# Ending an output projection with the other row tile, and feeding half of the next products early

## The chip, the cores and the metric

One core of one Trainium2 chip runs the whole program. The metric is the device time of one execution in microseconds (us), the median of several runs. TensorE multiplies and writes to PSUM (8 banks of 512 f32 columns on 128 partitions), VectorE and ScalarE do the elementwise work, GpSimd (POOL) the powers and broadcasts, SyncE (SP) issues the DMAs that bring the weights from HBM.

## The reference, cut to what matters

Two layers run on 256 tokens of 1024 features. Each has a mixer (gated convolution and latent attention) and a mixture of experts, and both are modulated by vectors that are computed from c.

```python
for l in range(2):
    mod = silu(c) @ w_ada[l] + b_ada[l]               # 6 vectors of 1024
    sh1, sc1, gt1, sh2, sc2, gt2 = split(mod, 6)
    h = rmsnorm(x, g_mix[l]) * (1 + sc1) + sh1
    x = x + gt1 * mixer(h, ...)                       # ends with merged @ w_o[l]
    h = rmsnorm(x, g_ffn[l]) * (1 + sc2) + sh2
    x = x + gt2 * moe(h, ...)

# in moe: scores of 16 experts, a choice of 2, the experts' products, and a shared expert
    shared = (silu(h @ w_s_gate) * (h @ w_s_up)) @ w_s_down      # 1024 x 256, 1024 x 256, 256 x 1024
```

## The kernel before, in words

The tokens are two tiles of 128 rows, 0 and 1. Weights come through a ring of five slots of 2 MB (`ring`). A list `chunks`, built once, fixes the order in which SP asks for them; each entry names the event that frees its slot, and SP waits for that of the entry five places back before it issues an entry. SP handles the list strictly in order. One further load, the first half of the first experts' gate and up weights, goes to another buffer ("early") ahead of the entry `EARLY_BEFORE(l)`, which is the first half of w_o; it waits until the last head's queries and keys have been turned.

The change concerns the stretch from the output projection to the gathers of the experts' tokens:

- Projection. `WO_GROUPS` cuts merged @ w_o into five groups (tile, first column, width, PSUM bank): two halves of 512 columns for tile 1, and 512, 256 and 256 columns for tile 0, in the order 1, 0, 1, 0, 0. TensorE runs them at L2058. A group of 512 columns is 16 instructions, as every f32 product here is two passes.
- VectorE follows with `add_gated(n)` (two instructions, L1409 and L1410): gate times product, added to the residual x. ScalarE squares what was added (`square_mixed`, L775), VectorE makes the mean (`mean_square`, `more_mean_square`), POOL takes the power -1/2 (L700), VectorE norms the tile in two halves (`norm_tile`, L1145), TensorE turns it (`turn_x`, eight transposes, L1746) into banks 3 to 6, and ScalarE and VectorE modulate it from there into hT (`modulate_half`, L798 and L1176; each instruction takes one block of 128 features, both tiles).
- In layer 0, VectorE also scales the next layer's first modulation rows in this stretch (`scale_rows(s3, ...)`, eight instructions of 128x2048 at L1346 and L1348, two for each of four chunks ("ada", 3, 0 to 3)), placed by hand between the additions. TensorE sums their columns (`ada_reduce`) and turns them (`ada_turn`).
- Then the router's products on hT (L2077), the shared expert's gate in two blocks and its up part in two (`shared_block`, 16 instructions on 256 columns each, L2085), between them the turn of the scores (L2093), the choice on VectorE (L1453 to L1489), the ranks (L2104 to L2108), the list of experts in their places (L1528), for which SP waits before it asks for the further experts, and the gathers (L2118), low parts of the tokens first, into banks `FIRST_BANKS`.

An engine executes its instructions in the order in which they are written; semaphores (`signal`) order the engines among each other.

Of the kernel before, what the change touches and what calls it, by code (L numbers as in the profile page):

```python
# [28 lines left out]
ACT = mybir.ActivationFunctionType  # L29
# [6 lines left out]
P = 128  # L36
EPS = 1e-6
ROPE_THETA = 10000.0
BANK = 512
# [19 lines left out]
def trunk(nc, x, c, positions, w_ada, b_ada, g_mix, g_ffn, w_in, conv_w, g_q_a, w_uq, g_kv_a, w_ukv,  # L59
# [44 lines left out]
    GATHER = ((0, 2), (2, 5), (5, PASSES))  # L104
    FIRST_BANKS = (6, 7, 0, 1, 2, 3, 5, 6)

    WO_GROUPS = ((1, 0, BANK, 2), (0, 0, BANK, 0), (1, BANK, BANK, 3), (0, BANK, BANK // 2, 1),
                 (0, BANK + BANK // 2, BANK // 2, 0))  # L110
# [10 lines left out]
    with ExitStack() as ctx:  # L121
# [210 lines left out]
        xn_ready = signal("x_normed", 4 * T)  # L332
        xnT_ready = signal("x_turned", 8)
        hT_act = signal("hT_blocks_by_scalar", 2)
        hT_dve = signal("hT_blocks_by_vector", 2)
# [182 lines left out]
        for l in range(L):  # L518
            if l:
                in_chunk(l, "lat", o_lat, LAT, lat_psum(l, T))  # L520
                in_chunk(l, "cc", o_cc, CW, unit_psum(l, 3))
                in_chunk(l, "cx", o_cx, CW, unit_psum(l, 4))
            in_chunk(l, "cb", o_cb, CW, unit_psum(l, 6))
            chunk(("conv", l), [(NB, 0, 0, w_conv_out[l].rearrange("(c p) n -> p c n", p=P))], unit_psum(l, 10))

            in_chunk(l, "ga0", o_ga, BANK, unit_psum(l, 12))
            ada_chunks(3 * l + 1, [0])
            in_chunk(l, "ga1", o_ga + BANK, BANK, unit_psum(l, 14))
            ada_chunks(3 * l + 1, [1, 2])
            in_chunk(l, "gb0", o_gb, BANK, unit_psum(l, 16))  # L530
            ada_chunks(3 * l + 1, [3])
            ada_chunks(3 * l + 2, [0])
            in_chunk(l, "gb1", o_gb + BANK, BANK, unit_psum(l, 18))
            ada_chunks(3 * l + 2, [1, 2])
            chunk(("attn", l), [(NB, 0, 0, w_attn_out[l].rearrange("(c p) n -> p c n", p=P))], unit_psum(l, UNITS))
            ada_chunks(3 * l + 2, [3])
            for i in range(2):
                chunk((f"wo{i}", l), [(C, 0, 0, w_o[l, :, i * BANK:(i + 1) * BANK].rearrange("(c p) n -> p c n", p=P))],
                      mix_psum(l, 2 + 3 * i))
                if l + 1 < L:  # L540
                    ada_chunks(3 * l + 3, range(i, 1 + 3 * i))
            chunk(("shared", l), [(2 * C, g * C + 4 * h, 0, feature_rows(w[l], h))
                                  for g, w in enumerate((w_s_gate, w_s_up)) for h in range(2)], s_up_psum(l))
            for i in range(STEPS + 1):
                if i < STEPS:
                    gate_up_chunks(l, i)
                if i:
                    down_chunks(l, i - 1)
# [183 lines left out]
        def _(act):  # L732
# [52 lines left out]
            def square_mixed(l):  # L785

                for n, (row, first, width, _) in enumerate(WO_GROUPS):
                    act.wait_ge(*mix_added(l, n + 1))
                    square(row, first, width, first // (BANK // 2) // 2 + (n == 4)).then_inc(mix_squares.sem, 1)

            def modulate_half(l, which):

                act.wait_ge(*gain_ready(l, which + 1))
                for b in range(2):
                    act.wait_ge(*xnT_ready(l, 4 * which + b + 1))
                    for k in range(2):
                        q = 2 * b + k
                        ins = nc.scalar.activation(hT[:, q, :], psum[:, 3 + b, k * S:(k + 1) * S], ACT.Identity,  # L798
                                                   bias=sh_of(l, which)[:, q:q + 1],
                                                   scale=gain[:, l % 2, which, q:q + 1])  # L800
                    ins.then_inc(hT_act.sem, 1)
# [46 lines left out]
            for l in range(L):  # L848
# [122 lines left out]
                if l + 1 < L:  # L971
                    mod_columns(3 * l + 3, 7)
                act.wait_ge(*s_gate_psum(l))
                nc.scalar.activation(s_tanh.rearrange("p c s -> p (c s)"), psum[:, 4, :], ACT.Tanh, scale=0.5) \
                    .then_inc(s_tanh_ready.sem, 1)
# [81 lines left out]
        def _(ve):  # L1057
# [112 lines left out]
            def modulate_half(l, which):  # L1170

                for b in range(2, 4):
                    ve.wait_ge(*xnT_ready(l, 4 * which + b + 1))
                    for k in range(2):
                        q = 2 * b + k
                        ins = nc.vector.tensor_scalar(hT[:, q, :], psum[:, 3 + b, k * S:(k + 1) * S],  # L1176
                                                      gain[:, l % 2, which, q:q + 1], sh_of(l, which)[:, q:q + 1],
                                                      ALU.mult, ALU.add)
                    ins.then_inc(hT_dve.sem, 1)
# [51 lines left out]
            for l in range(L):  # L1231
# [191 lines left out]
                if more:  # L1423
                    scale_rows(s3, 4, 5, 6)
                add_gated(2)
                if more:
                    scale_rows(s3, 7)
                ve.wait_ge(*mix_squares(l, 2))
                link(mean_square(mean_sq[:, 0:T], sumsq[:, :, 0], D))
                ve.wait_ge(*mix_squares(l, 3))  # L1430
                more_mean_square(1, 1).then_inc(ms_ready.sem, 1)
                gains(s2)
                add_gated(3)
                norm_tile(l, 6, 1)
                ve.wait_ge(*mix_squares(l, 4))
# [70 lines left out]
                def slots_chosen(dst, slots, a, b):  # L1506
# [26 lines left out]
                link(nc.vector.scalar_tensor_tensor(out=flat_act, in0=s_tanh.rearrange("p c s -> p (c s)"), scalar=1.0,  # L1533
                                                    in1=psum[:, 4, :], op0=ALU.add, op1=ALU.mult))
                nc.vector.scalar_tensor_tensor(out=flat_act, in0=flat_act, scalar=0.5, in1=psum[:, 5, :],
# [208 lines left out]
        def _(pe):  # L1744
# [22 lines left out]
            def turn_x(l, which, tiles=range(T)):  # L1767

                for t in tiles:
                    for b in range(4):  # L1770
# [3 lines left out]
                        for k in range(2):  # L1774
                            q, bank = (2 * b + k, 3 + b) if l or which else FIRST_TURNED[2 * b + k]
                            ins = turn(psum[:, bank, k * S + t * P:k * S + (t + 1) * P], xn[:, t, q * P:(q + 1) * P])
                        if t == (0 if which else T - 1):
                            ins.then_inc(xnT_ready.sem, 1)
# [127 lines left out]
            for l in range(L):  # L1906
# [139 lines left out]
                for n, (t, first, width, bank) in enumerate(WO_GROUPS):  # L2046
                    half = first // BANK
                    if n in (0, 2):
                        pe.wait_ge(*loaded((f"wo{half}", l)))
                        w = slot((f"wo{half}", l), C)  # L2050
                    if n == 4:
                        pe.wait_ge(*mix_added(l, 2))
                    at = first % BANK
# [10 lines left out]

                pe.wait_ge(*mod_ready(0, 3 * l + 2))
                turn_x(l, 1, [1])
                if l + 1 < L:
                    ada_reduce(3 * l + 3, 7)
                turn_x(l, 1, [0])

# [8 lines left out]
                ins.then_inc(router_psum.sem, 1)  # L2079
                pe.wait_ge(*loaded(("shared", l)))  # L2080
                w = slot(("shared", l), 2 * C)

                def shared_block(m, bank, sig=None):
                    for q in range(C):
                        ins = nc.tensor.matmul(psum[:, bank, (m % FC) * S:(m % FC + 1) * S], w[:, m // FC * C + q, m % FC * P:(m % FC + 1) * P],  # L2085
                                               hT[:, q, :], start=q == 0, stop=q == C - 1)
                    if sig:
                        ins.then_inc(sig.sem, 1)

                shared_block(0, 4)  # L2090
                pe.wait_ge(*router_copied(l))
# [4 lines left out]
                if l + 1 < L:  # L2096
                    ada_turn(3 * l + 3, 7)
                shared_block(1, 4, s_gate_psum)
                shared_block(2, 5)

                pe.wait_ge(*chosen(l))
                if l + 1 < L:
# [6 lines left out]
                    .then_inc(rank_psum.sem, 1)  # L2109
                shared_block(3, 5, s_up_psum)  # L2110

# [12 lines left out]
                pe.wait_ge(*low_ready(l))  # L2124
                for n in range(6):
                    gather_part(n, FIRST_BANKS[n], x_low, True, False)
                for n in range(C):
                    if n == 0:
                        pe.wait_ge(*high_ready(l, 1))
                    elif n == C // 2:  # L2130
                        pe.wait_ge(*high_ready(l, 2))
                    elif n == 6:
                        pe.wait_ge(*s_act_ready(l))
                    elif n == 7:
                        pe.wait_ge(*hE_act(l, 1))
                    if n >= 6:
                        gather_part(n, FIRST_BANKS[n], x_low, True, False)
                    gather_part(n, FIRST_BANKS[n], x_high, False, True).then_inc(gather_psum.sem, 1)

# [214 lines left out]
```

## Time and profile before

| | us |
|---|---|
| median of 3 runs | 745.84 (745.21 to 749.52) |
| profiled execution, its time | 749.88 |
| profiled execution, its span | 747.8 |
| TensorE busy | 685.5 |
| VectorE busy | 367.3 |

The chain of waits follows the program back from its last instruction, at each step to what released it. Where it names an engine and a line, that work set the end; where it names a DMA, an engine waited for data. Durations and places in the text are from this one execution, in us from the start of its span. The busy time of TensorE is modelled at the ends of instructions, so the distance of the starts in a row of equal instructions is used as the cost of one.

### The profile page before, as it was taken

The numbers are of one execution on the slowest core, as the hardware profiler recorded it, in microseconds if no ns is written. First come the engines' busy times: TensorE is split into PE (matmuls) and PEld (weight loads), VectorE is DVE, ScalarE is ACT, GpSimd is POOL, SyncE is SP. The second block draws the span as 40 slices with busy tenths as digits, with TensorE's granted clock in tenths as the row PEclk, the third lists the DMA queues.
The fourth block names the chain that finished last, engine by engine and source line by source line (L and its number), as shares of the span: only waits on it lengthen the run. The fifth ranks groups of instructions, "written<-read, shape, count | busy, mean of one in ns | idle before, by whom it ended". The sixth has DMA issues, their size and how long they took to land.

```text
span 747.8 us, 8833 instructions
## 1 busy us (share of the span) xinstructions
PE 685.5 (92%) x3258; PEld 457.7 (61%) x3258; DVE 367.3 (49%) x733; ACT 150.4 (20%) x355; POOL 36.4 (5%) x35
## 2 busy tenths in 40 slices
PE   1999998999997999989779999899999989997985
PEld 0667787888745864434346878788875667442432
DVE  2202255757677674264261032757664367514625
ACT  1202242222001142111131112123210113301111
POOL 1000030001010000000000001200200000000000
PEclk9999999999998999999989999899999999999999
DMA  8999342689979768999999252366899425799994
GB/s 269 374 340 400 117 161 78 251 343 398 363 307 389 283 226 284 401 403 391 390 346 394 69 183 113 112 225 259 354 346 407 155 111 188 246 397 399 396 390 179
DMA packets 81605, 213.79 MB, mean 286 GB/s; under 512 B 7374, under 2 KB 16660, under 8 KB 76440
## 3 DMA queue, kind: packets, MB, share of 16 engines
q1 hardware_dynamic: 78432, 211.57, 75.6%
q10 hardware_dynamic: 3128, 1.63, 0.9%
q8 instruction: 27, 0.44, 0.2%
q14 instruction: 18, 0.15, 0.1%
HBM read 212.13 MB, written 1.05 MB: 285 GB/s over the span
## 4 chain that ended last, share of the span: by engine, by line
PE 70%; DMA 9%; DVE 8%; SPq 7%; issue 2%; ACT 2%; POOL 0%; DVEq 0%; POOLq 0%; ACTq 0%
PE psum L1794 24%; PE psum L2203 9%; SPq L626 7%; PE psum L2058 6%; DMA ring<-in_w_e_up 5%; PE psum L1746 4%; PE psum L1870 4%; PE psum L2085 4%; PE psum L2118 4%; PE psum L2232 3%; DMA ring<-in_w_ada 3%; PE psum L2019 2%; PE psum L1915 2%; PE psum L2245 2%; PE psum L1855 1%
## 5 line engine op out<-in xcount | busy, mean ns | idle before, releaser
L1794 PE MATMUL psum<-hT,ring 128*128 128x256 f32 x768 | 172.0, 382 | 0.0
L1794 PEld LDWEIGHTS psum<-hT,ring 128*128 128x128 f32 x768 | 147.5, 192 | 21.3 <-issue 0.8
L2203 PE MATMUL psum<-ring,work 128*32 128x512 f32 (+2 forms) x480 | 94.9, 603 | 13.8 <-DMA ring<-in_w_e_up 13.8
L2203 PEld LDWEIGHTS psum<-ring,work 128*32 128x32 f32 (+2 forms) x480 | 31.4, 131 | 74.3 <-issue 64.3
L1746 PE MATMUL psum<-ident,work 128*128 128x128 f32 (+3 forms) x266 | 43.1, 296 | 21.8 <-DVE work L1145 9.6
L1746 PEld LDWEIGHTS psum<-ident,work 128*128 128x128 f32 (+3 forms) x266 | 32.5, 149 | 42.8 <-issue 19.6
L1794 PE MATMUL psum<-work,ring 128*128 128x256 f32 x256 | 56.2, 380 | 1.9 <-DVE work L1332 1.1
L2058 PE MATMUL psum<-ring,work 128*128 128x512 f32 (+1 forms) x160 | 55.9, 508 | 0.0
L1794 PEld LDWEIGHTS psum<-work,ring 128*128 128x128 f32 x256 | 48.4, 190 | 10.1 <-DVE work L1332 2.0
L2232 PE MATMUL psum<-ring,work 128*32 128x512 f32 (+2 forms) x256 | 51.5, 597 | 2.5 <-DMA ring<-in_w_e_down 1.2
L1348 DVE SCALAR_TENSOR_TENSOR work<-ring,c_act,work 128x2048 f32<-128x2048 f32 x21 | 49.6, 2361 | 2.9 <-DMA ring<-in_w_ada 2.6
L1673 DVE SCALAR_TENSOR_TENSOR w_lat<-psum,slot_weight,gate_rows 128x512 f32<-128x512 f32 x28 | 21.0, 749 | 51.1 <-PE psum L2232 51.1
L2058 PEld LDWEIGHTS psum<-ring,work 128*128 128x128 f32 x160 | 30.1, 190 | 25.2 <-issue 23.7
L700 POOL TENSOR_TENSOR rstd<-mean_sq,minus_half 128x1 f32<-128x1 f32 (+2 forms) x14 | 21.0, 1503 | 374.8 <-DVE mean_sq L1128 202.3
L1011 ACT ACTIVATE y_high<-w_lat 128x512 fp32r<-128x512 f32 x28 | 17.7, 631 | 91.8 <-DVE w_lat L1679 91.8
L1642 DVE SCALAR_TENSOR_TENSOR work<-work,psum 128x256 f32<-128x256 f32 x14 | 5.9, 419 | 61.2 <-ACT work L1016 61.2
L2232 PEld LDWEIGHTS psum<-ring,work 128*32 128x32 f32 (+2 forms) x256 | 16.2, 129 | 30.0 <-issue 25.7
L1348 DVE SCALAR_TENSOR_TENSOR w_lat<-ring,c_act,w_lat 128x2048 f32<-128x2048 f32 x14 | 33.1, 2367 | 0.2
L1870 PE MATMUL psum<-hT,ring 128*128 128x256 f32 x128 | 29.9, 384 | 0.5 <-ACT hT L822 0.5
L2085 PE MATMUL psum<-hT,ring 128*128 128x256 f32 x128 | 29.0, 383 | 0.0
L1870 PEld LDWEIGHTS psum<-hT,ring 128*128 128x128 f32 x128 | 23.8, 190 | 7.0 <-issue 3.5
L2245 PE MATMUL psum<-y_high,combT 128*128 128x512 f32 x56 | 24.7, 442 | 2.1 <-DVE y_low L1684 2.1
(245 smaller groups left out, 750.4 us busy)
## 6 DMA issues: line engine op xcount, KB each, us to landing
ring<-in_w_ada SPq DMA_DIRECT2D x20, 2048.0 KB, 8.7
ring<-in_w_in SPq DMA_DIRECT2D x12, 2048.0 KB, 11.3
ring<-in_w_e_down SPq DMA_DIRECT2D x16, 1024.0 KB, 12.8
ring<-in_w_e_gate SPq DMA_DIRECT2D x64, 256.0 KB, 6.6
ring<-in_w_e_up SPq DMA_DIRECT2D x64, 256.0 KB, 7.4
ring<-in_w_e_down SPq DMA_DIRECT2D x32, 512.0 KB, 11.5
ring<-in_w_e_gate SPq DMA_DIRECT2D x28, 512.0 KB, 9.8
ring<-in_w_e_up SPq DMA_DIRECT2D x28, 512.0 KB, 10.5
```

Source lines behind the costliest of these rows:

```text
L626: sp.dma_start(dst, src).then_inc(signalled.sem, 16)
L700: gp.tensor_tensor(rstd[:, at], mean_sq[:, at], minus_half[:, at], ALU.pow) \
L1348: ins = nc.vector.scalar_tensor_tensor(out=acc, in0=w[:, k, :], scalar=c_act[:, q, 0:1], in1=acc, op0=ALU.mult, op1=ALU.add)
L1746: return nc.tensor.transpose(dst, src, ident[0:src.shape[0], 0:src.shape[0]])
L1794: ins = nc.tensor.matmul(psum[:, b, m * S:(m + 1) * S], w[:, q, a + m * P:a + (m + 1) * P], src[:, q, :], start=q == 0, stop=q == k - 1)
L1870: ins = nc.tensor.matmul(psum[:, FIRST_BANK[n], m * S:(m + 1) * S], w[:, k, a + m * P:a + (m + 1) * P], hT[:, q, :], start=q == 0 and m == ...
L2058: ins = nc.tensor.matmul(psum[:, bank, 0:width], merged[:, q, t * P:(t + 1) * P], w[:, q, at:at + width], start=q == 0, stop=q == C - 1)
L2085: ins = nc.tensor.matmul(psum[:, bank, (m % FC) * S:(m % FC + 1) * S], w[:, m // FC * C + q, m % FC * P:(m % FC + 1) * P], hT[:, q, :], st ...
L2118: ins = nc.tensor.matmul(psum[:, bank, 0:at.stop - at.start], part_x[:, t, q * P:(q + 1) * P], onehot[:, t, at], start=start and t == 0, s ...
L2203: ins = nc.tensor.matmul(psum[k * width:(k + 1) * width, 4 + i % 2, :] .rearrange("p (g n) -> p g n", g=2), hE[:, q, i * P + k * width:i * ...
L2232: ins = nc.tensor.matmul(psum[k * width:(k + 1) * width, 7 - half, :], aT[:, q, k * width:(k + 1) * width], w[:, k * FC + q, :], start=q = ...
L2245: ins = nc.tensor.matmul(psum[:, 2 * t + half, :], combT[:, i, t * P:(t + 1) * P], part_y[:, half * BANK:(half + 1) * BANK], start=False, ...
```

## The change

The projection runs both halves of tile 1 first and then tile 0's three groups. Tile 1's norm is made while tile 0's groups run; TensorE turns it ahead of the last group. ScalarE alone modulates it, in eight instructions of 128 columns, placed in its program behind the square of the third group. When the projection has ended, TensorE waits for the shared expert's weights and runs tile 1's half of the gate blocks 0 and 1 (128 columns each, in bank 2 instead of 4), with `ada_reduce` between them, and then turns tile 0. `modulate_half` does tile 0 alone here, the router follows on both tiles, and of the gate blocks only tile 0's halves are left. VectorE's scalings are placed anew between the additions, and the gains are made earlier. Bank 2 moves one place back in `FIRST_BANKS`, so five low gathers instead of six go ahead of the high ones. In the list of chunks the first modulation chunk of the next layer goes ahead of w_o, and the other three behind both halves.

```diff
-    FIRST_BANKS = (6, 7, 0, 1, 2, 3, 5, 6)
+    FIRST_BANKS = (6, 7, 0, 1, 3, 2, 5, 6)
-    WO_GROUPS = ((1, 0, BANK, 2), (0, 0, BANK, 0), (1, BANK, BANK, 3), (0, BANK, BANK // 2, 1),
+    WO_GROUPS = ((1, 0, BANK, 2), (1, BANK, BANK, 3), (0, 0, BANK, 0), (0, BANK, BANK // 2, 1),
                  (0, BANK + BANK // 2, BANK // 2, 0))
...
             ada_chunks(3 * l + 2, [3])
+            if l + 1 < L:
+                ada_chunks(3 * l + 3, [0])
             for i in range(2):
                 chunk((f"wo{i}", l), [...],
-                      mix_psum(l, 2 + 3 * i))
-                if l + 1 < L:
-                    ada_chunks(3 * l + 3, range(i, 1 + 3 * i))
+                      mix_psum(l, 3 + 2 * i))
+            if l + 1 < L:
+                ada_chunks(3 * l + 3, range(1, 4))
...
                     square(row, first, width, first // (BANK // 2) // 2 + (n == 4)).then_inc(mix_squares.sem, 1)
+                    if n == 2:
+                        act.wait_ge(*gain_ready(l, 2))
+                        for q in range(C):
+                            if q % 2 == 0:
+                                act.wait_ge(*xnT_first(l, q // 2 + 1))
+                            a = q % 2 * S + P
+                            ins = nc.scalar.activation(hT[:, q, P:2 * P], psum[:, 3 + q // 2, a:a + P], ACT.Identity,
+                                                       bias=sh_of(l, 1)[:, q:q + 1], scale=gain[:, l % 2, 1, q:q + 1])
+                        ins.then_inc(hT_first.sem, 1)
...
             def modulate_half(l, which):
+                at = slice(0, P if which else S)
...
-                        ins = nc.vector.tensor_scalar(hT[:, q, :], psum[:, 3 + b, k * S:(k + 1) * S],
+                        ins = nc.vector.tensor_scalar(hT[:, q, at], psum[:, 3 + b, k * S:k * S + at.stop],
...
                 add_gated(1)
                 if more:
-                    scale_rows(s3, 4, 5, 6)
+                    scale_rows(s3, 4)
+                gains(s2)
+                ve.wait_ge(*mix_squares(l, 1))
+                link(mean_square(mean_sq[:, 1:2], sumsq[:, 1, 0:1], D))
+                ve.wait_ge(*mix_squares(l, 2))
+                more_mean_square(1, 1).then_inc(ms_ready.sem, 1)
+                if more:
+                    scale_rows(s3, 5)
+                norm_tile(l, 6, 1)
                 add_gated(2)
                 if more:
+                    scale_rows(s3, 6)
+                add_gated(3)
+                ve.wait_ge(*mix_squares(l, 3))
+                link(mean_square(mean_sq[:, 0:1], sumsq[:, 0, 0:1], D))
+                if more:
                     scale_rows(s3, 7)
-                ve.wait_ge(*mix_squares(l, 2))
-                link(mean_square(mean_sq[:, 0:T], sumsq[:, :, 0], D))
-                ve.wait_ge(*mix_squares(l, 3))
-                more_mean_square(1, 1).then_inc(ms_ready.sem, 1)
-                gains(s2)
-                add_gated(3)
-                norm_tile(l, 6, 1)
                 ve.wait_ge(*mix_squares(l, 4))
                 link(more_mean_square(0, 1))
                 add_gated(4)
...
                     if n == 4:
-                        pe.wait_ge(*mix_added(l, 2))
+                        pe.wait_ge(*mod_ready(0, 3 * l + 2))
+                        turn_x(l, 1, [1])
+                        pe.wait_ge(*mix_added(l, 3))
...
-                pe.wait_ge(*mod_ready(0, 3 * l + 2))
-                turn_x(l, 1, [1])
+                pe.wait_ge(*loaded(("shared", l)))
+                w_shared = slot(("shared", l), 2 * C)
+                def shared_block(m, bank, at=slice(0, S), sig=None):
...
+                pe.wait_ge(*hT_first(l))
+                shared_block(0, 2, slice(P, S))
                 if l + 1 < L:
                     ada_reduce(3 * l + 3, 7)
+                shared_block(1, 2, slice(P, S))
                 turn_x(l, 1, [0])
...
-                shared_block(0, 4)
+                shared_block(0, 2, slice(0, P))
...
-                shared_block(1, 4, s_gate_psum)
+                shared_block(1, 2, slice(0, P), s_gate_psum)
                 shared_block(2, 5)
...
-                for n in range(6):
+                for n in range(5):
                     gather_part(n, FIRST_BANKS[n], x_low, True, False)
```

## Rows read from the trace of the kernel before

**Rows 1.** The page: its span, and its chain's shares by engine.
```profile
span 747.8 us, 8833 instructions
...
PE 70%; DMA 9%; DVE 8%; SPq 7%; issue 2%; ACT 2%; POOL 0%; DVEq 0%; POOLq 0%; ACTq 0%
```
**Rows 2.** Chain of waits in layer 0: start us, length us, what.
```profile
204.96 7.06 PE psum L2058 x16
...
219.39 8.68 DMA ring<-in_w_ada
...
228.16 2.36 DVE work L1348
...
230.54 0.70 DVE work L1409
...
236.91 0.44 DVE work L1409
...
239.99 1.97 PE psum L1746 x8
...
244.57 3.65 PE psum L2085 x16
...
259.63 3.79 PE psum L2118 x32
```
**Rows 3.** Timeline of TensorE, layer 0: start, length, engine, line, out<-in, count.
```profile
212.33 20.81 PE L2058 MATMUL psum<-ring,work 128*128 128x512 f32 x64
```
**Rows 4.** Chain of waits in layer 1.
```profile
576.19 20.66 PE psum L2058 x64
...
600.37 0.45 PE psum L1746 x2
...
604.03 3.65 PE psum L2085 x16
...
615.15 3.56 PE psum L2085 x16
```
**Rows 5.** Stretches, TensorE alone: length, busy (count), granted clock, DMA share, GB/s.
```profile
238.00:238.50 0.50, 0.50 (x8) 0.50 0.97 393
```
**Rows 6.** Chain of waits: one-column products, and turns, each with its weights.
```profile
21.30 0.80 PE psum L1841 x8
...
175.46 1.34 PE psum L1746 x12
```
**Rows 7.** Timeline of VectorE, layer 1, from the split of tokens to the list.
```profile
604.52 2.29 DVE L1448 TENSOR_TENSOR x_low<-work 128x2048 fp32r<-128x2048 f32 x1
...
608.30 0.18 DVE L1453 TENSOR_SCALAR work<-work 128x32 f32<-128x32 f32 x1 [1.49 <-ACT work L969]
...
612.73 0.18 DVE L1484 CAST sel_b<-work 128x32 bf16<-128x32 f32 x1
...
618.20 0.17 DVE L1528 CAST place_i<-place_expert 128x16 int32<-128x16 f32 x1
```
**Rows 8.** Timelines of ScalarE and VectorE, layer 1: modulation of both tiles.
```profile
600.91 1.93 ACT L798 ACTIVATE hT<-psum,mod_cols,gain 128x256 f32<-128x256 f32 x4 [2.54 <-PE psum L1746]
...
601.45 1.90 DVE L1176 TENSOR_SCALAR hT<-psum,gain,mod_cols 128x256 f32<-128x256 f32 x4 [0.53 <-PE psum L1746]
```
**Rows 9.** Timeline of SP's DMA issues, layer 0.
```profile
176.84 0.34 SPq L626 DMA_DIRECT2D work<-in_w_e_gate  x1
...
187.12 0.38 SPq L626 DMA_DIRECT2D ring<-in_w_o  x1
...
192.11 0.37 SPq L626 DMA_DIRECT2D ring<-in_w_o  x1
```
**Rows 10.** DMA issues near 187.1, near 192.1, from 583: KB, us to landing.
```profile
ring<-in_w_o SPq DMA_DIRECT2D x1, 2048.0 KB, 9.0
...
ring<-in_w_o SPq DMA_DIRECT2D x1, 2048.0 KB, 14.3
...
ring<-in_w_e_up SPq DMA_DIRECT2D x2, 512.0 KB, 5.3
```

## What I predict, and why

> **What bounds the kernel.** I read the page first: the profiled execution has a span of 747.8 us and took 749.88 us, 4.0 us over the median of 745.84, so the sum below is a difference and is carried to the median as it stands. TensorE carries 70% of the chain of waits [rows 1]. Then I read the chain through the stretch that the change touches, in both layers. In layer 0 the output projection starts at 204.96, but from 219.39 the chain leaves TensorE: the last modulation chunk is asked for only when the second group of the projection has ended, it lands 8.68 us later, and VectorE, which needs it ahead of the third residual addition, runs late until the last addition at 236.91 [rows 2]. TensorE's last projection product had ended at 233.14 (212.33 + 20.81) [rows 3]; tile 0 is turned at 239.99, 6.85 us later. In layer 1 there is no modulation work; the projection ends at 596.85 and tile 0 is turned at 600.37, 3.52 us later, which is only the latency of addition, square, power and norm [rows 4]. From there to the gathers the chain is TensorE in both layers: 259.63 - 239.99 = 19.64 us in layer 0, 618.71 (615.15 + 3.56) - 600.37 = 18.34 us in layer 1. The clock explains most of the difference: in layer 0 it stands at half (1.2 GHz) at 238.0, after TensorE had stood idle for some 3 us from 233.1 [rows 5]. Call T the start of turning tile 0 and R the end of the router's products (244.57 and 604.03); everything after R (ranks, the list of experts that SP waits for, the gathers) hangs on it.
>
> **After R: the shared gate's halves.** A block is 16 instructions on 256 columns, 3.56 to 3.65 us. The change leaves 16 on 128 columns after R in blocks 0 and 1. No row shows a product of this form on 128 columns. Below, it cannot beat the bare weight load, 0.80/8 = 0.10 us [rows 6]; above, it is the whole 0.228 (3.65/16) if nothing is saved. The nearest row is the turns, same 128x128 f32 weights, same 128 columns, each with its own load: 1.34/12 = 0.112 [rows 6]. I take 0.112: 1.8 us a half block, 3.5 us saved in each layer. Three other things could take TensorE's place:
> - VectorE masks and splits the tokens until R + 2.8 (604.52 + 2.29) and then needs 4.6 us from the scores to the choice (608.3 to 612.9) [rows 7]. The choice comes at R + 7.4 or 7.5. TensorE gets there at R + 1.8 + 0.35 + 1.8 + 3.5 = R + 7.45 in layer 1 and 0.5 later in layer 0 (turn of the modulation row). So it is 0.1 at most.
> - From the ranks to the expert list VectorE takes 3.2 us (615.15 to 618.37) [rows 4, 7]; it now ends near R + 11.35 instead of R + 14.34. SP's expert loads wait for that, so their start moves along, by 3.0 us from R on.
> - Bank 2 is held by the shared gate until it is used, so ten low gathers instead of twelve precede the first high one: 0.12 us each (3.79/32) [rows 2]; they still cover ScalarE's copy of the high part up to 0.2 us.
>
> Old R to gathers is 15.06 (layer 0) and 14.67 (layer 1), new 11.6 and 11.15: -3.45 and -3.5.
>
> **T to R.** The modulation of tile 0 now has 128 columns. The old one takes 0.48 us an instruction on ScalarE and VectorE (1.93/4, 1.90/4) [rows 8]; a half costs between 0.24 and 0.48, I take 0.33. Layer 1's old 3.66 us (604.03 - 600.37) falls by four such instructions on VectorE, 0.6: 3.1. Layer 0's 4.58 falls to the same 3.1, if the clock stays up.
>
> **Layer 1 before T.** Tile 1's turn (8 instructions, 0.9 to 1.0 us) moves from behind the projection to before its last group, so the projection ends 0.95 later, at 597.8. Then 2 x 1.8 us of tile 1's gate products: T = 601.4. The norm is ready at 597.8 + 3.52 = 601.3, so they just fill the wait. ScalarE's eight modulations of tile 1 (8 x 0.33 = 2.6 us from about 593.7) end at 596.3, under the last group; without that cover they would delay TensorE's wait for them one for one, and the square of group 4, which is queued behind them, and with it VectorE's last addition. T is 1.0 later, R 0.45 later, the gathers 3.05 earlier. **Layer 1: -3.05.** The slot of w_o's half 0 comes free one group later, and with it an expert chunk that is used only after the gathers; POOL's power for tile 1 starts earlier, with nothing else queued there: both nothing.
>
> **Layer 0, the queue of SP.** The modulation chunk is now asked for ahead of w_o, when the gate units end (187.12). But the early expert load (2 MB in four DMAs, asked for at 176.84 before) is tied to the first half of w_o, and that stands one place later: SP now reaches it only behind the modulation chunk, so it goes out at 187.5 to 189.3 and lies ahead of w_o. The DMAs land in order, 2 MB each, (206.4 - 196.1)/2 = 5.15 us apart (187.12 + 9.0 and 192.11 + 14.3 for w_o's halves, with the modulation chunk between them) [rows 9, 10]; from an idle queue one takes 8.68 [rows 2]. New landings: modulation chunk 195.8, early 201.0, w_o half 0 at 206.1, half 1 at 211.3, the other three modulation chunks 216.4, 221.6, 226.7 (the last asked for near 209.6, since it now waits for the first one's scaling). So the projection starts 1.15 late, with bounds 0 (the queue 1.2 us faster) and 2.5 (slower by half a chunk), and VectorE gets the second chunk at 216.4.
> TensorE: groups end at 213.15, 220.5, 227.4, 230.85 (0.47 for the modulation turn), turn of tile 1, last group ends at 235.3. VectorE from 216.4: six scalings of 2.36, two additions of 1.4, one of 0.85 (2 x 0.70; half of it) [rows 2], norm 1.3, small ones 1.0, so the last addition starts at 216.4 + 14.15 + 3.65 + 2.3 = 236.5 against 236.91. It still sets when tile 0 is normed: 236.5 + 3.1 = 239.6.
> TensorE has three pieces ahead of T: two half blocks and the column sums of modulation (1.0 us, before under the idle time): 235.3 + 1.8 + 1.0 + 1.8 = 239.9 = T, against 239.99. It is filled now, so the clock should stay at full. It adds a wait for the shared weights, behind which all of TensorE is queued. They are asked for at 227.4 (before, right behind the chunk of 219.39; now w_o's half 0 must be free). They are four DMAs of 512 KB, issued within some 1.7 us; the later ones of such a four land 5.3 us after their issue from an idle queue [rows 10], one of 2 MB after 8.68: 234.4 to 236.1 against a need at 235.3. I take nothing and keep 0.8 for the range. R = 239.9 + 3.1 = 243.0, 1.55 earlier, and 3.45 after it. **Layer 0: -5.0.**
>
> **Sum**: -5.0 - 3.05 = -8.05, so 737.8 us by the median (741.8 in an execution like the profiled one). With w_o 2.5 us late, 0.8 for the shared weights and 0.12 us a product it is -5.5; with punctual w_o and 0.108 it is -9.5. Own range: 736.3 to 740.3.
>
> **Rivals.**
> - *The weight load is not hidden under 128 columns.* Each half block would cost load plus stream, 16 x (0.10 + 0.114, half of 0.228) = 3.4 us, nearly a whole one. Nothing is saved after R; T comes 3.1 us later in layer 1's gap and as much in layer 0's: R +3.5 and +1.6, in all +5.1, 750.9 us, the slower side. It decides from 0.17 us an instruction on, where the total is about zero. Against it: 0.112 for the turns, and 256 columns at 0.228 including their loads, where load plus stream would be above 0.3. The Trainium skill, "TensorE: Matmul & The Clock Gate", Part 3 (What overlaps and what doesn't), has weight loads overlapping running matmuls only for different row groups, which would make it this case; the turns' rows disagree. Chance 0.06.
> - *Layer 0 gives nothing.* If w_o lands 4 us late or more, since the early load goes ahead of it, VectorE and TensorE both shift, T is near 244, and the 3.45 pay for it: only layer 1's 3.05 is left, 742.8 us. For it: the chunk, the early load and w_o's first half are 6 MB in 19 us, which leaves the queue no pause. Against it: the order of landing is that of issue. Chance 0.16.
> - *The gain does not reach the end.* The experts' loads fill the queues later, and if their time started at a fixed point, layer 0's gain would go: 742.8 too. Against it: SP waits for the expert list, which moves along, and ring slots come free by TensorE. Chance 0.06.
> - *More.* With w_o punctual, products at 0.108 and a quicker router than priced, 735 to 736. Chance 0.06.
>
> **How the numbers follow.** The forecast has 0.62; for what I have not named on the slow side I leave 0.04. A change of under 1% (7.5 us, below 738.4) is about what a measurement of this kernel cannot tell from none. Seven tenths of the forecast's range and the last rival lie beyond it: 0.43 + 0.06 = 0.49 faster. The rest of the forecast, the two 742.8 and the weight load's 750.9 lie within: 0.19 + 0.16 + 0.06 + 0.06 = 0.47. The unnamed 0.04 lie beyond 753.3. The range goes from 735 up to the rivals at 742.8 and stops at 743.5.
>
> **What would show it.** Right: L2085 on 128 columns near 0.112 us apart, no idle time of TensorE between the projection and tile 0's turn, full clock there, 11.2 to 11.6 us from R to the first gather, first projection product near 206 in layer 0. Wrong: 0.17 or more a product; a wait of TensorE for the shared weights or for tile 1's modulation; w_o after 208; a later start of the expert loads than the gathers' shift explains.

## The result, and the profile after

The changed kernel took 740.21 us (737.78 to 743.91) against 746.42 (745.21 to 749.52) of the kernel before beside it: a ratio of 0.9907, 95% interval 0.9885 to 0.993. A second comparison, later, gave 0.9938 (0.9916 to 0.996). So it is faster, by 0.9% and 0.6%, some 5 to 7 us; 8.05 us were predicted.

The page of the changed kernel, where [rows 1] answer:

```profile
span 736.0 us, 8985 instructions
...
PE 680.1 (92%) x3322; PEld 455.6 (62%) x3322; DVE 366.8 (50%) x735; ACT 155.2 (21%) x371; POOL 38.4 (5%) x35
...
PE 69%; DMA 10%; DVE 8%; SPq 7%; issue 2%; ACT 2%; POOL 1%; DVEq 0%; ACTq 0%; POOLq 0%
```

The spans differ by 11.8 us, far more than the medians. A span should not be read alone: the stages say where the time went. First the chain of waits in layer 0 (start, length, what), beside [rows 2]; the column sums after which the projection may start end at 205.30 here (204.24 + 1.06, in the timeline below) and at 204.96 before.

```profile
204.75 18.77 DMA ring<-in_w_ada
...
223.55 2.36 DVE work L1363
...
226.64 2.58 POOL rstd L704
...
229.31 1.28 DVE work L1159 x2
...
237.79 0.44 DVE work L1424
...
240.88 0.45 PE psum L1767 x2
...
244.00 1.98 PE psum L2096 x16
...
252.17 3.56 PE psum L2096 x16
255.72 4.05 PE psum L2147 x32
```

From there to the first gather it is 255.72 - 205.30 = 50.42 us, 54.67 before (259.63 - 204.96): -4.25. The chain still goes through VectorE up to tile 0's turn (T, 240.88), but the router's products end at 244.00 (R), and 11.72 us later the gathers begin, 15.06 before.

The same view of layer 1, beside [rows 4]:

```profile
567.13 17.19 PE psum L2083 x48
...
592.22 0.44 PE psum L1767 x2
...
595.32 1.98 PE psum L2096 x16
...
603.10 3.56 PE psum L2096 x16
606.66 4.05 PE psum L2147 x32
```

From the projection's second group to the gathers: 39.53 us, 42.52 before (576.19 to 618.71): -2.99. The waits view lists none of TensorE here. Both layers together: -7.2 us.

The timeline of TensorE in layer 0 shows how the pieces lie (the last brackets: idle time before, and what ended it):

```profile
204.24 1.06 PE L1773 MATMUL psum<-w_lat,ones_f 128*32 128x512 f32 x8
206.66 7.13 PE L2083 MATMUL psum<-ring,work 128*128 128x512 f32 x16 [1.35 <-DMA ring<-in_w_o]
...
235.62 2.02 PE L2096 MATMUL psum<-hT,ring 128*128 128x128 f32 x16
237.61 1.06 PE L1773 MATMUL psum<-work,ones_f 128*32 128x512 f32 x8
238.61 2.05 PE L2096 MATMUL psum<-hT,ring 128*128 128x128 f32 x16
240.88 1.25 PE L1767 MATMUL psum<-ident,work 128*128 128x128 f32 x8 [0.22 <-DVE work L1159]
```

Tile 1's two half blocks and the column sums fill what was idle time, up to 0.22 us. TensorE's stretches of 2 us there (length, busy, granted clock, DMA share, GB/s) show full clock, where [rows 5] have 0.50:

```profile
236.00:238.00 2.00, 2.00 (x19) 1.00 1.03 393
238.00:240.00 2.00, 2.00 (x20) 1.00 0.95 354
```

**Where the rest of the span came from.** The table is worked out from the chains and TensorE's timelines. The stretches are: from the end of the column sums to layer 0's gathers; from there to layer 1's second projection group; from there to layer 1's gathers; from there to the end. The first and third hold all that the change rearranges. The table leaves out the start, up to the end of the column sums: 204.55 to 208.00 us in the ten profiles, in no order that follows the edits.

```
kernel                              to gathers 0   middle   to gathers 1   to the end
before                                    54.67    316.56          42.52        129.1
changed                                   50.42    311.41          39.53        129.3
changed, again                            50.92    310.71          39.54        130.7
whole gate blocks, layer 0                54.84    311.3           39.54        130.9
whole gate blocks, both layers            54.70    310.8           43.88        130.8
old order of chunks                       54.69    311.0           39.54        131.4
early load first                          48.28    310.48          39.53        131.7
VectorE's other order                     50.06    312.05          39.55        129.4
both of these                             48.28    310.10          39.54        130.6
tile 1 turned late                        53.33    311.8           42.46        131.1
```

The middle is 310.1 to 312.1 us in all nine profiles but that of the kernel before, also in the three variants that take as long as it by their ratios (whole gate blocks in both layers, old order of chunks, tile 1 turned late). So the 5 us that it is longer there don't come from the change. The traces show most of them. In layer 1's attention TensorE waits 1.8 and 0.7 us in all ten profiles; behind that the granted clock stays at 1.00 in nine of them, and in the profile of the kernel before it is 0.50. The same 32 products in the chain of the kernel before, and in that of whole gate blocks in both layers:

```profile
483.35 8.68 PE psum L1794 x32
```

```profile
481.57 6.92 PE psum L1817 x32
```

With the short instructions ahead of them this makes 3.1 us. Another 1.3 to 1.8 are a wait for an expert's weights, 3.77 us in the kernel before and 1.9 to 2.5 in eight of the others (0.7 in one). The profiled execution of the kernel before, with 749.88 us, lies 3.5 over its median, and that of the change, with 737.78, 2.4 under its own; how often the kernel before meets the half clock there is not known, since it was profiled once. Without the middle and the end, the stages give -7.2 and, in the second comparison, -6.7 us; the two ratios give -6.9 and -4.6.

### The profile page after: what moved, and what is told of

Same layout as the page of the kernel before. It is cut to its first block, busy times and chain, and to the rows that moved or that the text cites. A ratio compares the mean times of both kernels' runs of the same rounds, so it can differ in the third digit from the quotient of the medians.

```text
span 736.0 us, 8985 instructions
## 1 busy us (share of the span) xinstructions
PE 680.1 (92%) x3322; PEld 455.6 (62%) x3322; DVE 366.8 (50%) x735; ACT 155.2 (21%) x371; POOL 38.4 (5%) x35
## 4 chain that ended last, share of the span: by engine, by line
PE 69%; DMA 10%; DVE 8%; SPq 7%; issue 2%; ACT 2%; POOL 1%; DVEq 0%; ACTq 0%; POOLq 0%
PE psum L1817 25%; PE psum L2232 9%; SPq L630 6%; DMA ring<-in_w_e_up 4%; DMA ring<-in_w_ada 4%; PE psum L1893 4%; PE psum L2083 4%; PE psum L2147 4%; PE psum L1767 4%; PE psum L2096 3%; PE psum L2261 3%; PE psum L2042 2%; PE psum L1938 2%; DVE work L1363 2%; PE psum L2274 2%
## 5 line engine op out<-in xcount | busy, mean ns | idle before, releaser
L1817 PE MATMUL psum<-hT,ring 128*128 128x256 f32 x768 | 170.4, 380 | 0.0
L1817 PEld LDWEIGHTS psum<-hT,ring 128*128 128x128 f32 x768 | 146.3, 191 | 20.8 <-issue 0.8
L2232 PE MATMUL psum<-ring,work 128*32 128x512 f32 (+2 forms) x480 | 96.2, 614 | 11.9 <-DMA ring<-in_w_e_up 11.8
L1767 PE MATMUL psum<-ident,work 128*128 128x128 f32 (+3 forms) x266 | 40.5, 283 | 15.4 <-DVE work L1335 3.6
L1767 PEld LDWEIGHTS psum<-ident,work 128*128 128x128 f32 (+3 forms) x266 | 30.5, 141 | 35.2 <-issue 16.5
L704 POOL TENSOR_TENSOR rstd<-mean_sq,minus_half 128x1 f32<-128x1 f32 (+2 forms) x14 | 23.0, 1645 | 367.5 <-DVE mean_sq L1142 195.9
L1893 PE MATMUL psum<-hT,ring 128*128 128x256 f32 x128 | 29.9, 384 | 0.5 <-ACT hT L836 0.5
L2096 PE MATMUL psum<-hT,ring 128*128 128x128 f32 (+1 forms) x192 | 30.1, 313 | 0.0
L2096 PEld LDWEIGHTS psum<-hT,ring 128*128 128x128 f32 x192 | 26.6, 191 | 3.4 <-issue 1.7
L1893 PEld LDWEIGHTS psum<-hT,ring 128*128 128x128 f32 x128 | 23.8, 190 | 7.0 <-issue 3.5
```

Source lines behind the costliest of these rows:

```text
L704: gp.tensor_tensor(rstd[:, at], mean_sq[:, at], minus_half[:, at], ALU.pow) \
L1767: return nc.tensor.transpose(dst, src, ident[0:src.shape[0], 0:src.shape[0]])
L1817: ins = nc.tensor.matmul(psum[:, b, m * S:(m + 1) * S], w[:, q, a + m * P:a + (m + 1) * P], src[:, q, :], start=q == 0, stop=q == k - 1)
L1893: ins = nc.tensor.matmul(psum[:, FIRST_BANK[n], m * S:(m + 1) * S], w[:, k, a + m * P:a + (m + 1) * P], hT[:, q, :], start=q == 0 and m == ...
L2096: ins = nc.tensor.matmul(psum[:, bank, a + at.start:a + at.stop], w_shared[:, m // FC * C + q, m % FC * P:(m % FC + 1) * P], hT[:, q, at], ...
L2232: ins = nc.tensor.matmul(psum[k * width:(k + 1) * width, 4 + i % 2, :] .rearrange("p (g n) -> p g n", g=2), hE[:, q, i * P + k * width:i * ...
```

## The experiments

Some variants are two lines shorter ahead of the change, so their lines are numbered two lower (L2094 is L2096).

**The change again**, unaltered, as the base of the others.

> The changed kernel once more, beside the next three on one chip. Both theories: 0.9% under the kernel before, as measured, so about 0.991 of it. The stretch from the first gather of layer 0 to the start of layer 1's projection (303.9 us in the changed kernel's profile, 309.0 before) is not touched by the change: if its 5.1 us are chance, this run's value lies anywhere between or near these; if they belong to the change, it is 303.9 again within 1 us.

741.41 us against 746.74, ratio 0.9938 (0.9916 to 0.996). What TensorE waited for between 200 and 262 (in total, times, longest), here and below the waits view:

```profile
PE psum L2083 <- DMA ring<-in_w_o: 1.5, 1, 1.5
PE psum L2096 <- DMA ring<-in_w_s_up: 0.8, 1, 0.8
PE psum L2116 <- ACT hT L812: 0.4, 1, 0.4
```

In this execution T is set by the shared weights, 0.8 us late, and not by VectorE: three things, the weights, VectorE's norm and TensorE's own pieces, come within a microsecond of each other. Layer 0 gains 3.75 instead of 4.25. The stretch that the expectation asked about came back at 303.2 us (255.47 to 558.65), which by its own terms would give the 5.1 us to the change; the three variants named under the table, and the half clock shown there, speak against that.

**Whole gate blocks behind the router, in layer 0 or in both layers.** Tile 1 is still normed, turned and modulated early, but the gate's products run on 256 columns behind the router's, as before. This separates the new order from the half blocks.

```diff
-                shared_block(0, 2, slice(P, S))
+                if not (l == 0):
+                    shared_block(0, 2, slice(P, S))
...
-                shared_block(0, 2, slice(0, P))
+                shared_block(0, 2, slice(0, S if l == 0 else P))
```

Block 1 is edited alike; in the second kernel the condition holds for both layers.

> In layer 0 the two half blocks of tile 1 are left out of the gap and the gate blocks run whole behind the router's products, as before the change; layer 1 and all else as changed. Theory (the gain is the half blocks that fill TensorE's wait, and it is carried to the end): tile 0 is turned no earlier, since VectorE sets it (240.9), the router's end to the first gather is 15.1 us again instead of 11.7, and with an idle TensorE the clock may fall to half and cost up to 1 us more: 3.4 to 4.9 us slower than the changed kernel, 0.995 to 0.998 of the one before. Rival (layer 0's gain does not reach the end, as the experts' loads set the time): as the changed kernel, 0.991.

> The same in both layers: no half block in the gap, the gate blocks whole behind the router in layers 0 and 1, projection order, norm, modulation of tile 1 and chunk order as changed. Theory: layer 1 loses its 3.4 us as well and keeps the 0.9 us by which tile 1's turn delays the projection's end, so 7 to 9 us slower than the changed kernel: 1.000 to 1.003 of the kernel before, that is, the reordering by itself is worth nothing. Rival (the earlier norm and the order of the chunks carry a good part of the gain): 0.994 to 0.997.

In layer 0 alone: 744.33 us, 0.9978 (0.996 to 0.9997). In both: 748.16 us, 1.0015 (0.9995 to 1.0035). The gain goes with the half blocks, layer by layer: layer 0 gives back 3.9 to 4.4 us, layer 1 4.35. That the time of the whole follows layer 0's gathers (0.9938 to 0.9978, 2.9 us by the medians, for 3.9 in the stage) also shows that this gain is carried to the end. T does not come earlier without the half blocks: in layer 0 it comes 35.52 us after the column sums, against 35.58, so they lay wholly in a wait. That wait returns, and with it the half clock. The first kernel's timeline of TensorE, and a stretch of it:

```profile
240.36 1.06 PE L1773 MATMUL psum<-work,ones_f 128*32 128x512 f32 x8 [1.84 <-DVE work L1363]
243.52 1.26 PE L1767 MATMUL psum<-ident,work 128*128 128x128 f32 x8 [2.10 <-DVE work L1159]
```

```profile
245.00:247.00 2.00, 1.99 (x16) 0.50 1.00 408
```

The second kernel's layer 1, the same two views:

```profile
597.81 1.23 PE L1767 MATMUL psum<-ident,work 128*128 128x128 f32 x8 [3.63 <-DVE work L1159]
```

```profile
599.00:601.00 2.00, 1.86 (x17) 0.50 0.94 383
```

So the reordered projection without the half blocks is worth nothing in layer 0 and costs 1.36 us in layer 1 (43.88 against 42.52): tile 1's turn now precedes the last group, so T comes 0.97 us later, with 3.63 us of idle time ahead of it, and the first whole block behind the router, at the half clock, takes 4.01 us instead of 3.65.

**Tile 1 turned late.** The turn goes back behind the last group, the half blocks stay.

```diff
                     if n == 4:
-                        pe.wait_ge(*mod_ready(0, 3 * l + 2))
-                        turn_x(l, 1, [1])
                         pe.wait_ge(*mix_added(l, 3))
...
+                pe.wait_ge(*mod_ready(0, 3 * l + 2))
+                turn_x(l, 1, [1])
                 pe.wait_ge(*loaded(("shared", l)))
```

> The changed kernel with tile 1 turned behind the projection's last group, as before the change, instead of ahead of it. Theory (ScalarE's eight modulations, 2.9 us, are hidden only because the turn comes ahead of the last group, and the square of group 4, queued behind them, holds VectorE's last addition): TensorE waits 2.5 us for tile 1's modulation, tile 0's norm is ready some 3.3 us later, 2.5 to 3.3 us more in each layer: 5 to 6.6 us slower than the changed kernel, 0.998 to 1.001 of the one before. Rival (the turn's place only moves TensorE's 0.9 us about): as the changed kernel within 1 us.

746.79 us against 747.01, 1.0006 (0.999 to 1.0022): the whole gain is gone. The timeline of TensorE in both layers, and of ScalarE in layer 1:

```profile
238.92 2.02 PE L2096 MATMUL psum<-hT,ring 128*128 128x128 f32 x16 [2.49 <-ACT hT L800]
...
594.18 3.81 PE L2096 MATMUL psum<-hT,ring 128*128 128x128 f32 x32 [2.50 <-ACT hT L800]
```

```profile
591.13 2.91 ACT L800 ACTIVATE hT<-psum,mod_cols,gain 128x128 f32<-128x128 f32 x8 [5.01 <-PE psum L1767]
```

TensorE waits 2.5 us for the eight modulations, and 2.9 us per layer are lost (53.33 against 50.42, 42.46 against 39.53); of the stages' 7.2 us 1.4 are left, which the ratio doesn't show. This is the cover that the prediction named: the last group of the projection hides 2.9 us of ScalarE.

**The old order of chunks.** The modulation chunks go back among w_o's halves, with the rest of the change kept.

```diff
-            if l + 1 < L:
-                ada_chunks(3 * l + 3, [0])
             for i in range(2):
                 chunk((f"wo{i}", l), [...], mix_psum(l, 3 + 2 * i))
-            if l + 1 < L:
-                ada_chunks(3 * l + 3, range(1, 4))
+                if l + 1 < L:
+                    ada_chunks(3 * l + 3, range(i, 1 + 3 * i))
```

> The changed kernel with the chunks in the order from before the change: in layer 0 the first modulation chunk between w_o's halves and the early load at 177 us again; projection, norm, half blocks as changed. Theory (the chunk order is what lets the new projection order go on without VectorE waiting): no wait of TensorE for w_o, but the last modulation chunk waits for w_o's first half, which is now free only after the third group, some 21.4 us behind the projection's start, and lands 8.7 us later; VectorE then has two scalings and two additions ahead of tile 0's norm, so tile 0 is turned near 39 us behind the possible start of the projection instead of 35.6: 3 to 4 us slower than the changed kernel, 0.996 to 0.998 of the one before. Rival (the early load that now goes ahead of w_o costs as much as the order saves): as the changed kernel or faster, 0.990 or less.

745.77 us, 0.9996 (0.9974 to 1.0019); layer 0 takes 54.69, so its gain is gone, though w_o is punctual here; layer 1 keeps its own. By the stages 3.0 us should be left, by the ratio 0.3 are (between 1.9 faster and 1.4 slower); this was not settled. Timelines of TensorE, VectorE and SP:

```profile
240.47 3.44 PE L2094 MATMUL psum<-hT,ring 128*128 128x128 f32 x16 [4.75 <-DMA ring<-in_w_s_up]
```

```profile
235.33 2.35 DVE L1361 SCALAR_TENSOR_TENSOR work<-ring,c_act,work 128x2048 f32<-128x2048 f32 x1 [4.45 <-DMA ring<-in_w_ada]
```

```profile
205.70 22.63 SPq L628 DMA_DIRECT2D ring<-in_w_ada  x3
228.38 0.94 SPq L628 DMA_DIRECT2D ring<-in_w_s_gate  x2
```

The last chunk is issued only near 228.3: it takes the slot of w_o's first half, which the first and the third group use now, where before the first two did (219.39, [rows 2]). VectorE waits 4.45 us for it, and the shared weights, next in SP's list, land 4.75 us after TensorE wants them. It is the weights that set T (246.89), where the expectation had VectorE: its norm starts at 243.63. The new order of chunks is thus no extra but a condition of layer 0's gain.

**The early expert load first.** One line puts the early load back ahead of the modulation chunk.

```diff
-        EARLY_BEFORE = lambda l: ("wo0", l)
+        EARLY_BEFORE = lambda l: ("ada", 3 * l + 3, 0) if l + 1 < L else ("wo0", l)
```

> The changed kernel with the early expert load asked for ahead of the modulation chunk in layer 0, where it was before the change relative to the heads (when the last head's queries and keys are turned, near 177 us). Theory (the load in front of w_o made TensorE wait 1.35 us and VectorE 1.7 us): no wait for w_o, the modulation chunks 4 to 5 us earlier, TensorE then sets the turn of tile 0 at the projection's start + 33.9: 1.3 to 1.8 us faster than the changed kernel, 0.989 of the one before. Rival (VectorE's order sets it anyway): T no more than 0.3 us earlier, 0.991.

737.41 us, 0.987 (0.9848 to 0.9892), better than the change itself on the same chip (0.9938). SP's issues and TensorE's timeline of this kernel:

```profile
180.78 0.43 SPq L630 DMA_DIRECT2D work<-in_w_e_up  x1
189.73 0.38 SPq L630 DMA_DIRECT2D ring<-in_w_ada  x1
190.15 4.93 SPq L630 DMA_DIRECT2D ring<-in_w_o  x2
```

```profile
206.50 1.06 PE L1773 MATMUL psum<-w_lat,ones_f 128*32 128x512 f32 x8
207.49 7.13 PE L2083 MATMUL psum<-ring,work 128*128 128x512 f32 x16
...
241.21 1.04 PE L1767 MATMUL psum<-ident,work 128*128 128x128 f32 x8
```

TensorE goes from the column sums to T without a pause, 241.37 - 207.56 = 33.81 us (by the chain), where the change took 35.58 and 36.45. The gathers come at 48.28 instead of 50.42 and 50.92. So the displaced early load cost 2.1 to 2.6 us of layer 0's gain. (The medians of the two kernels, 741.41 and 737.41, differ by 4.0; the rest is not explained.)

**VectorE's other order, alone and with the early load first.** Tile 1's norm moves behind the third addition, and the scaling that stood ahead of it one place forward; POOL's power then runs beside an addition out of PSUM.

```diff
                 if more:
-                    scale_rows(s3, 4)
+                    scale_rows(s3, 4, 5)
                 gains(s2)
...
-                if more:
-                    scale_rows(s3, 5)
-                norm_tile(l, 6, 1)
                 add_gated(2)
+                norm_tile(l, 6, 1)
```

> The changed kernel with VectorE's scaling 5 ahead of tile 1's mean square and the third residual addition between mean square and norm, so that no scaling of 128x2048 from two SBUF tensors runs while POOL takes tile 1's power in layer 0. Theory (POOL is locked out for the length of the scaling: 2.56 us instead of 0.6): the power takes 0.6 to 1.2 us, VectorE's wait for it vanishes, its last addition starts 0.4 us earlier; the whole time moves by less than 0.5 us, since TensorE sets the turn of tile 0 as well. Rival (the power was long because POOL had been idle, or for what ran before on POOL): 2.56 us again.

> Early load ahead of the modulation chunk and the new order on VectorE together. Theory (with the early load out of the way TensorE alone sets layer 0 up to the turn of tile 0): 33.8 us from the projection's start to the turn as with the early load alone, 0.987 of the kernel before. Rival (VectorE still sets it): up to 0.7 us less, 0.986.

Alone, in one execution: 737.77 us, layer 0 at 50.06, T 35.54 us after the column sums, as in the change (35.58), though VectorE no longer sets it. Both together: 736.48 us against 747.01, 0.9865 (0.9842 to 0.9888), layer 0 at 48.28 like the early load alone. VectorE's order thus brings nothing that can be measured. The version with both has the lowest median that was measured, but the intervals don't separate it from the early load alone; its ratio is below both of the change's (0.9907 and 0.9938).

## Why the prediction was right, and where it was wrong

**After R: right.** In layer 1, 32 products on 128 columns take 3.57 us (588.64 to 592.22 in the chain), 0.1116 each against the 0.112 taken from the turns; behind the router, with the changeover, 1.98/16 = 0.124. R to the gathers took 11.72 and 11.34 us (11.6 and 11.15 predicted). The rival of a weight load that isn't hidden falls: its 3.4 us for a half block at full clock is not in the trace. The Trainium skill ("TensorE: Matmul & The Clock Gate", Part 3, What overlaps and what doesn't) has weight loads overlap running matmuls only for a different row group, by which this rival would be the case. The trace, with 0.1116 us a product, does not agree, and it decides.

**T to R: right.** 3.12 and 3.10 us against 3.1. The timelines of ScalarE (tile 1, then tile 0) and VectorE in layer 0 have the half modulation at 2.89/8 = 0.36, 1.51/4 = 0.38 and 1.37/4 = 0.34 us, priced at 0.33 where [rows 8] gave 0.48 for the whole:

```profile
232.59 2.89 ACT L800 ACTIVATE hT<-psum,mod_cols,gain 128x128 f32<-128x128 f32 x8
...
241.41 1.51 ACT L812 ACTIVATE hT<-psum,mod_cols,gain 128x128 f32<-128x128 f32 x4 [2.20 <-PE psum L1767]
```

```profile
241.95 1.37 DVE L1191 TENSOR_SCALAR hT<-psum,gain,mod_cols 128x128 f32<-128x128 f32 x4
```

**Layer 1: right**, -2.99 against -3.05. T comes 0.91 later than before (592.22 - 567.13 = 25.09, 600.37 - 576.19 = 24.18), 1.0 predicted, and the half blocks just fill the wait.

**Layer 0: right in its mechanism, wrong in one term.** -4.25 and -3.75 were measured, -5.0 predicted. The step that failed is "T, against 239.99", the claim that T would stay where it was. From the column sums it came 0.55 later in the profile of the change and 1.42 later in the second one. Its own sum of TensorE's pieces was good (239.9 - 206.1 = 33.8 against 33.81 where nothing was waited for). What was mis-sized is what lies around it:
- w_o was 1.35 and 1.47 late, not 1.15. Its place behind the early load is as predicted; SP's timeline of the change shows the queue:

```profile
187.47 0.37 SPq L630 DMA_DIRECT2D ring<-in_w_ada  x1
...
189.45 0.44 SPq L630 DMA_DIRECT2D work<-in_w_e_up  x1
189.93 7.61 SPq L630 DMA_DIRECT2D ring<-in_w_o  x2
...
228.03 0.82 SPq L630 DMA_DIRECT2D ring<-in_w_s_gate  x2
```

- The shared weights, asked for at 228.03 instead of 227.4, made TensorE wait 0 and 0.8 us: taken as nothing, with 0.8 kept in the range.
- VectorE reached the last addition at 237.79. The predicted 236.5 is 236.84 with this execution's later start: 0.28 of the difference is the second modulation chunk (217.02 against 216.74), 0.34 a wait for the third, which VectorE could use only at 223.55, and 0.56 a wait for POOL's power (last section); neither wait was priced, and the instructions took 0.2 less than priced. For T it cost at most the 0.22 that TensorE waited.

**The rivals.** "Layer 0 gives nothing" would need w_o 4 us late; it was 1.4. Its mechanism is real, though: the experiment with the early load first puts a price of 2.1 to 2.6 us on it. "The gain does not reach the end" falls by the whole blocks in layer 0. For "more", w_o would have had to be punctual; with that, the 0.987 and 0.9865 (some 737 us) are what the change could have given.

**The size.** The stages' -7.2 and -6.7 are the sum with layer 0's term corrected. The median, 740.21, lies at the upper end of the forecast's own range (736.3 to 740.3). Both ratios are inside the 1% that the prediction put the change just outside of; that so small a change can hardly be measured, as it also says, did not hold, since the intervals are 0.2% to either side. Why the second ratio gives 2 us less than its stages was not settled, nor why the old order of chunks and tile 1 turned late end 2.7 and 1.8 us above theirs; the stretches that no edit rearranges vary by about as much from one execution to another (the middle by 2.0, the end by 2.4 us over the nine).

## What to carry to other kernels

Work that fills a wait costs nothing there and is gone from the path behind it, and it pays a second time when it keeps the clock up: of the 3.9 to 4.4 us that a layer gives back without the half blocks, 3.6 (32 times 0.1116) are, as an estimate, their own length, and the rest is mostly the half clock. The reordering that makes it possible is by itself worth nothing here, so the sum should be made on the work that moves and not on the wait that closes. Before a load is put ahead in a list in which other loads are tied to their neighbours by name, see which of them it carries along: here one line that kept the early load in its place gave 2 us more. And where two profiled executions are compared, stretches that no edit touches should be subtracted first.

## What the runs showed of the hardware

In the kernel before, POOL's two powers of 128x1 in this stretch took 0.55 and 0.60 us. In the changed kernel tile 1's took 2.56, as in the six other profiles with its order on VectorE. The timelines of POOL and VectorE in layer 0:

```profile
226.64 2.56 POOL L704 TENSOR_TENSOR rstd<-mean_sq,minus_half 128x1 f32<-128x1 f32 x1 [15.14 <-DVE mean_sq L1142]
```

```profile
226.40 2.35 DVE L1363 SCALAR_TENSOR_TENSOR work<-ring,c_act,work 128x2048 f32<-128x2048 f32 x1
229.31 1.28 DVE L1159 TENSOR_SCALAR work<-x_sb,rstd 128x512 f32<-128x512 f32 x2 [0.56 <-POOL rstd L704]
```

VectorE's scaling, with two large inputs in SBUF, began 0.24 us ahead of the power and ended at 228.75; the power ended 0.45 us after that. In VectorE's other order it is back at 0.60, in both profiles, though POOL had been idle at least as long as here in one of them (17.70 us against 15.14), so it isn't the idle time. POOL's timeline there:

```profile
228.73 0.60 POOL L704 TENSOR_TENSOR rstd<-mean_sq,minus_half 128x1 f32<-128x1 f32 x1 [17.70 <-DVE mean_sq L1142]
```

The Trainium skill, "SBUF — State Buffer", Who interferes with whom, has a VectorE instruction with two SBUF inputs contend with a GpSimd instruction that reads SBUF, since its second input comes through a read port that the two engines share, and calls that sharing an exclusive lock. The trace agrees: 2.56 us behind the scaling, 0.60 beside an addition whose product comes out of PSUM.

The clock's price shows once more in the old order of chunks: TensorE, idle for 4.75 us, ran the next sixteen products on 128 columns in 3.44 us, at a granted clock of 0.51, and the sixteen behind the column sums in 2.05, at 1.00. That the wait alone does not decide it shows in layer 1's attention (above): after the same 1.8 and 0.7 us the clock fell in one profile of ten.
